# A two-block transformer kernel: rotated halves and doubled keys by transfers on GpSimd's queue, and a pair's transposed rows rounded in the pair's own row of the order

## The chip, the cores and the metric

One NeuronCore of one Trainium2 chip runs the whole program once. The metric is the device time of that execution in microseconds (us); less is better. The engines are TensorE (PE), VectorE (DVE), ScalarE (ACT), GpSimd (POOL) and SyncE (SP). Each works through its own list of instructions in order, and semaphores tie the lists together.

## The reference, cut to what matters

Two blocks follow one another on 256 tokens of width 1024, in fp32. The change lies in the second block, which runs two layers over a context stream (c) and a main stream (x). In each layer a stream is projected, and four branches are computed from the projection: a Fourier mix, a convolution, grouped-query attention (gqa) and differential attention (diff). Their outputs are gated, summed and projected, and a feed-forward part follows. What the change touches:

```python
def rope(x, cos, sin):
    half = x.shape[-1] // 2
    x1, x2 = x32[..., :half], x32[..., half:]
    return concatenate([x1 * cos - x2 * sin, x2 * cos + x1 * sin])

def diff_attend(q, k, v, lam):          # 4 heads, two maps each, width 64; v of width 128
    p = softmax(einsum("bhmqd,bhmkd->bhmqk", q, k) * DIFF_QK_DIM ** -0.5)
    w = p[:, :, 0] - lam * p[:, :, 1]
    return einsum("bhqk,bhkd->bhqd", w, v)

def gqa_attend(q, k, v):                # 8 query heads of width 64 on 2 key heads
    p = softmax(einsum("bhgqd,bhkd->bhgqk", q, k) * HEAD_DIM ** -0.5)
    return einsum("bhgqk,bhkd->bhgqd", p, v)
```

The main stream's queries and keys (of both attentions) are rotated with `rope`; the context's are not. The main stream attends to 512 keys (its own 256 and the context's), the context to its own 256. In the second layer the context only gives keys and values.

## The kernel before, in words

**Dense parts.** Activations are held transposed, 128 channels by 256 tokens. A weight is loaded by SP in units of 1 MB into one of four slots of `raw`; ACT rounds a unit to `w_high` (line 432), DVE takes the rest `w_rest` (line 438), and PE makes three products for each pair of blocks (line 877: high by high, high by rest, rest by high). A unit of 256 columns is 48 products. `split_rest` of unit u+1 stands on DVE at the start of unit u's step, and `split_high` of unit u+3 on ACT.

**The passes.** Layer by layer the passes are c0, x0, c1 and x1. A full pass (c0, x0, x1) runs the units conv_u, conv_g, four, q, kv, dq, dk, dv, gate0 and proj0; then the attention diff, then gqa, between whose tasks the units gate1, proj1, gate3, proj3 and gate2 are filled in by quarters of 12 products; then the rest. The pass c1 has only kv, dk and dv. DVE runs the 31 taps of the convolution between its weight splits (`taps`).

**The rotation.** In x0 and x1 PE multiplies q, dq, dk and the normalised k with a constant matrix `swap` (`swap_halves`, line 1408), which puts the other half of each head, with its sign, into the PSUM tensor M. That is 4 + 4 + 4 + 1 products of 128x256 in fp32; each shows as two records in the profile. q's stand ahead of the unit dq, the others ahead of the units 0, 1 and 2 of gate0. DVE then does three operations (`rotate_q`, `rotate_d`, `rotate_k`): M times the sines, x times the cosines, and the sum. rotate_q stands in the step of dq's unit 0, the others in the steps of gate0's units 0, 2 and 3.

**The doubled keys.** gqa wants each key head on both halves of the partitions. `double_k` (line 1417) makes two products with a constant matrix `dup`; ACT copies M to `kdup` (`doubled_out`, line 1895). In c0, x0 and x1 this stands inside diff (PE ahead of task 10's end, ACT at task 11); c1's stands between conv_u and conv_g of x1.

**The attention diff.** It has 16 tasks: 4 heads, each of two halves of the queries (qt), each of two maps. The two tasks of a half are called a pair here: task 2j has map 0, and task 2j+1, the odd one, ends the pair. Rows of the order are counted by tasks. A task on DVE: `negative_max` (a reduce over the scores, line 2166), and `normalise` (lines 2179 to 2187), which for the odd task joins both maps into the pair's rows; on ACT: `exponentials` (line 1635). PE makes the scores of the next pair (`score_maps`, line 1048) and then transposes the pair's rows (`turn`, line 1059). ACT rounds the transposed rows (`turned_high`, line 1642), DVE takes their rest (`turned_rest`, line 2192), and after every second pair PE multiplies them with the head's values (`values`, by `product`, line 877). In the list before, ACT's and DVE's parts on the transposed rows stand one row later than the odd task: behind the exponentials of two rows on ACT, and behind normalise of the next task on DVE. The end of a filled-in unit (`unit_ended`: on ACT the gate's tanh, line 1600, and `w_high` of a later unit; on DVE `w_rest` or a merge) stands in the row after its last quarter; units end at tasks 3, 6, 9, 12 and 15. Between the rows stand parts of the convolution: on DVE conv_centre in row 1, conv_mean_square in row 7, conv_scale (lines 2632 and 2634) in row 9, conv_split in row 11; on ACT conv_squares in row 2, conv_sqrt in row 8, conv_silu in row 10, and `head_square` (line 1981) in rows 13 and 15, for which PE's `head_sums` (line 1483) waits in row 14.

**GpSimd.** In the attentions POOL takes the rests of the operands q, k and v (line 850), each when ACT has rounded it. Earlier it issues a few transfers for the modulation (line 618).

Of the kernel before, what the change touches and what calls it, by code (L numbers as in the profile page):

```python
# [175 lines left out]
def build(nc, t, out, consts):  # L176
    ctx = ExitStack()
    with ctx:
# [61 lines left out]
        gate = sb("gate", [P, DC, T])  # L240

# [75 lines left out]
        def s5a(i):  # L317
# [76 lines left out]
        qk_sq, qk_sum, qk_ms, qk_root, qk_n, qk_rot, d_rot, kd_dup, kd_dupc = [  # L394
            sem(x) for x in ("qk_sq", "qk_sum", "qk_ms", "qk_root", "qk_n", "qk_rot", "d_rot",
                             "kd_dup", "kd_dupc")]
        qn_sum, qn_root = sem("qn_sum"), sem("qn_root")
        sq_added = sem("sq_added")
        on_sq, on_sum, on_ms, on_root = sem("on_sq"), sem("on_sum"), sem("on_ms"), sem("on_root")
# [68 lines left out]
        HID_OF = {"": 0, "c0": 1, "x0": 2, "x1": 3}  # L468
        DVE_CHUNKS = HC
# [298 lines left out]
        def _(pool):  # L768
# [74 lines left out]

            for key in TASKS:
                for at in range(-1, len(TASKS[key])):
# [13 lines left out]
        def _(pe):  # L859
# [490 lines left out]
            for num, (p, l, s) in enumerate(PASSES):  # L1350
# [6 lines left out]
                def fourier_heads():  # L1357
# [3 lines left out]
                    if nf:  # L1361
                        pe.wait_ge(kd_dupc, num)
# [25 lines left out]
                def turn_v():  # L1388
# [3 lines left out]
                    if rx is not None:  # L1392
                        pe.wait_ge(d_rot, 4 * rx + 1)
# [4 lines left out]
                def square_sums():  # L1398

                    if rx is not None:  # L1400
                        pe.wait_ge(d_rot, 4 * rx + 1)
# [3 lines left out]
                def swap_halves(src, n, bank):  # L1405

                    for c in range(n):
                        ins = mm(M[:, bank + c // 2, c % 2 * T:(c % 2 + 1) * T], swap[:, :], src[:, c, :], start=True, stop=True)
                    ins.then_inc(qk_rot, 1)

                def double_k(num, h, dst):

                    if PASSES[num][0] in ROPE_OF:
                        pe.wait_ge(d_rot, 4 * ROPE_OF[PASSES[num][0]] + 4)
                    pe.wait_ge(qk_n, num + 1)
                    pe.wait_ge(consts_in, 16 * 5)
                    mm(dst, dup[:, h, :], qk[:, HC, :], start=True, stop=True).then_inc(kd_dup, 1)

                def swap_q():
                    pe.wait_ge(qn_root, nf + 1)  # L1420
                    swap_halves(qk, HC, 2)

                def swap_dq():
# [1359 lines left out]
```

## Time and profile before

| | us |
|---|---|
| median of 3 runs | 2302.46 |
| lowest and highest of them | 2292.53, 2309.43 |
| the profiled execution, its own time | 2302.88 |
| its span in the profile | 2300.9 |
| granted TensorE clock, mean | 0.979 |

The span is what the profile's times count from and to; the execution's own time is 1.98 us longer. All durations below come from this one execution. "Busy" of PE is time with a product in flight, so it doesn't say that PE ran at its peak. PEclk 1.00 is 2.4 GHz, 0.50 is 1.2 GHz.

### The profile page before, as it was taken

How to read it: one execution, taken by the hardware profiler on the slowest of the kernel's cores; microseconds unless marked ns; L12 is line 12 of the kernel's file. 1: busy time of each engine (PE TensorE's matmuls, PEld its weight loads, DVE VectorE, ACT ScalarE, POOL GpSimd, SP SyncE). 2: the span in 40 equal slices, each digit the busy share in tenths (PEclk: the TensorE clock that was granted, in tenths of full speed). 3: DMA queues.
4: the chain of work that ended last, by engine and by line, in shares of the span. 5: the costliest groups of instructions: out<-in, count | busy, mean ns of one | idle time of the engine just before them, and what ended most of it. 6: DMA issues, size and time to landing. Idle time of an engine off the chain costs nothing.

```text
span 2300.9 us, 41539 instructions
## 1 busy us (share of the span) xinstructions
PE 2149.9 (93%) x17057; PEld 2010.5 (87%) x17057; DVE 1591.7 (69%) x2093; ACT 1009.6 (44%) x1198; POOL 260.5 (11%) x237
## 2 busy tenths in 40 slices
PE   8899999899999989999999879999999987999998
PEld 6675897799999878899999768999999986888998
DVE  7987656556588677655588868665567986866554
ACT  4112546443444554443453455443444445544332
POOL 3762004100100110000100210000010011000000
PEclk9999999999999999999999989999999998999999
DMA  7678675565655433565655323455555432335562
GB/s 247 240 275 317 239 252 203 173 197 183 201 176 169 129 104 116 170 196 184 205 171 165 111 73 100 155 167 183 201 166 174 147 129 73 102 119 165 183 201 74
DMA packets 290483, 393.07 MB, mean 171 GB/s; under 512 B 8518, under 2 KB 256669, under 8 KB 283677
## 3 DMA queue, kind: packets, MB, share of 16 engines
q1 hardware_dynamic: 285620, 383.53, 50.8%
q10 hardware_dynamic: 3624, 6.31, 0.8%
q8 instruction: 111, 1.82, 0.3%
q0 software_dynamic: 1088, 1.10, 0.3%
q14 instruction: 40, 0.32, 0.0%
HBM read 387.66 MB, written 3.15 MB: 170 GB/s over the span
## 4 chain that ended last, share of the span: by engine, by line
PE 79%; DVE 11%; ACT 4%; issue 3%; DMA 2%; POOL 0%; SPq 0%; DVEq 0%; ACTq 0%; POOLq 0%
PE L L877 64%; PE M L877 3%; DVE w_rest L438 3%; PE L L1138 2%; PE L L1124 2%; ACT w_high L432 1%; PE L L1151 1%; PE M L1374 1%; DVE work L2688 1%; DMA raw<-in_w_ada 1%; DVE m L2053 1%; DVE n_rest L2062 1%; DVE soft L2166 1%; PE L L1207 1%; DVE work_r L2192 1%
## 5 line engine op out<-in xcount | busy, mean ns | idle before, releaser
L877 PE MATMUL L<-n_high,w_high 128*128 128x256 f32 x3360 | 952.3, 283 | 25.0 <-DVE n_rest L2062 7.6
L877 PE MATMUL L<-n_rest,w_high 128*128 128x256 f32 x3360 | 936.4, 279 | 0.0
L877 PE MATMUL L<-n_high,w_rest 128*128 128x256 f32 x3360 | 936.3, 279 | 0.0
L438 DVE TENSOR_TENSOR w_rest<-raw,w_high 128x2048 fp32r<-128x2048 f32 x293 | 677.1, 2313 | 222.9 <-PE L L877 214.6
L432 ACT ACTIVATE w_high<-raw 128x2048 fp32r<-128x2048 f32 x293 | 561.1, 1916 | 345.2 <-PE L L877 306.0
L877 PEld LDWEIGHTS L<-n_high,w_high 128*128 128x128 f32 x3360 | 637.3, 190 | 45.7 <-issue 35.9
L877 PEld LDWEIGHTS L<-n_rest,w_high 128*128 128x128 f32 x3360 | 636.1, 189 | 0.7
L877 PEld LDWEIGHTS L<-n_high,w_rest 128*128 128x128 f32 x3360 | 635.9, 189 | 0.0
L877 PE MATMUL L<-hid_high,w_high 128*128 128x256 f32 x768 | 215.3, 280 | 3.1 <-DVEq L2489 3.1
L877 PE MATMUL L<-hid_high,w_rest 128*128 128x256 f32 x768 | 214.3, 279 | 0.0
L877 PE MATMUL L<-hid_rest,w_high 128*128 128x256 f32 x704 | 196.5, 279 | 0.0
L877 PEld LDWEIGHTS L<-hid_high,w_high 128*128 128x128 f32 x768 | 144.9, 189 | 4.6 <-issue 4.5
L2584 DVE SCALAR_TENSOR_TENSOR work<-work,tapc 128x256 f32<-128x256 f32 x360 | 147.1, 477 | 1.0 <-DVE m L2116 1.0
L835 POOL TENSOR_TENSOR m<-m 128x512 f32<-128x512 f32 x25 | 43.3, 1734 | 898.4 <-ACT m L1560 897.6
L877 PEld LDWEIGHTS L<-hid_high,w_rest 128*128 128x128 f32 x768 | 144.3, 188 | 0.0
L877 PE MATMUL L<-b_high,w_high 128*128 128x256 f32 x432 | 127.5, 295 | 13.1 <-DVE gate L2116 9.3
L877 PEld LDWEIGHTS L<-hid_rest,w_high 128*128 128x128 f32 x704 | 133.2, 189 | 0.1
L2486 DVE TENSOR_TENSOR gate<-gate,L 128x512 f32<-128x512 f32 x44 | 30.2, 687 | 142.8 <-PE L L877 142.8
L877 PE MATMUL L<-b_rest,w_high 128*128 128x256 f32 x432 | 124.2, 288 | 0.0
L877 PE MATMUL L<-b_high,w_rest 128*128 128x256 f32 x432 | 124.1, 287 | 0.0
L877 PEld LDWEIGHTS L<-b_high,w_high 128*128 128x128 f32 x432 | 85.9, 199 | 18.6 <-issue 18.0
L877 PEld LDWEIGHTS L<-b_rest,w_high 128*128 128x128 f32 x432 | 85.9, 199 | 0.3
(417 smaller groups left out, 2736.5 us busy)
## 6 DMA issues: line engine op xcount, KB each, us to landing
raw<-in_w_in SPq DMA_DIRECT2D x116, 1024.0 KB, 5.5
raw<-in_w_ffn SPq DMA_DIRECT2D x99, 1024.0 KB, 5.3
raw<-in_w_ada SPq DMA_DIRECT2D x32, 1024.0 KB, 6.4
raw<-in_w_out SPq DMA_DIRECT2D x16, 1024.0 KB, 4.9
raw<-in_w_gate SPq DMA_DIRECT2D x11, 1024.0 KB, 5.3
raw<-in_w_up SPq DMA_DIRECT2D x11, 1024.0 KB, 5.4
raw<-in_w_down SPq DMA_DIRECT2D x11, 1024.0 KB, 4.9
work<-in_w_ada SPq DMA_DIRECT2D x8, 1024.0 KB, 7.2
```

Of the source, the lines that this page charges most:

```text
L432: nc.scalar.activation(w_high[:, u.first % 4, :], raw[:, u.first % 4, :], ACT.Copy).then_inc(high_ready, 1)
L438: nc.vector.tensor_tensor(w_rest[:, u.first % 2, :], raw[:, u.first % 4, :], w_high[:, u.first % 4, :].bitcast(F32), ALU.subtract).then_in ...
L835: link(nc.gpsimd.tensor_tensor(first, first, m[:, 2 * b:2 * b + 2, :].rearrange("p a t -> p (a t)"), ALU.add))
L877: ins = mm(dst, a, b, start=first and i == 0, stop=last and i == 2, skip_group_check=skip)
L1124: ins = mm(bank[:, o * T:(o + 1) * T], w[:, c, o * P:(o + 1) * P], acts[:, c, :], start=c == 0, stop=c == DC - 1)
L1138: ins = mm(bank[:, a * T:(a + 1) * T], acts[:, c, a * P:(a + 1) * P], w[:, c, :], start=c == 0, stop=c == DC - 1)
L1151: ins = mm(L[32 * q:32 * q + 2, 2, :], silu_c[:, kc, :], raw[:, early_slot(i), q * 512:(q + 1) * 512], start=kc == 0, stop=kc == 7, skip_g ...
L1207: ins = mm(L[32 * r:32 * r + 32, 3, 0:T], CT[:, i, 4 * d + c, 32 * r:32 * r + 32], z[:, r, :], start=k == 0, stop=k == 3, skip_group_check ...
L1374: ins = mm(M[:, c // 2, c % 2 * T:(c % 2 + 1) * T], y1[:, c, a, k * P:(k + 1) * P], dft256[:, k, a, :], start=i == 0, stop=i == 3)
L2053: V.scalar_tensor_tensor((m if dst is None else dst)[:, c, :], h[:, c, :], gain(c), rstd[:, :] if root is None else root, ALU.mult, ALU.mu ...
L2486: V.tensor_tensor(hh, sg, L[:, k2, :], ALU.mult).then_inc(dve_step, 1)
L2584: V.scalar_tensor_tensor(acc[:, c, :], conv_in[:, c, bass.ds(k, T)], tapc[:, l, bass.ds(4 * k + c, 1)], acc[:, c, :], ALU.mult, ALU.add).t ...
```

## The change

1. The products with `swap` and `dup` are gone from PE, and with them ACT's `doubled_out` and the load of `dup`. GpSimd issues transfers from SBUF to SBUF instead. For a rotation, four transfers of 32 partitions each bring the other halves into `halves`, the two halves of the tensor m, which is free between the pass's norm and the merge of proj0. For doubled keys, four transfers of 64 partitions write `kdup`. All of these stand on POOL's queue ahead of the operands' rests of the pass's diff; c1's doubled keys stand ahead of x1's.
2. Plain halves have no sign, so the sines get it once, in c0 (`signed_sines`: a reduce of `swap` and a multiplication of 128x256). DVE's three operations for a rotation stay in their places; their operands are now all in SBUF, and they wait on the transfers (`half_in`).
3. In diff, turned_high and turned_rest stand in the odd task's own row, and unit_ended stands in even rows only, for the two rows before it. gqa and the first block's attention keep their order.

```diff
+            def other_halves(i, dst, x):
+                for b in range(4):
+                    pool.dma_start(dst[32 * b:32 * (b + 1)], x[32 * (b ^ 1):32 * (b ^ 1) + 32]).then_inc(half_in[i], 16)
+            def rotation_operands(p, rx):
+                evacuated(pool, p + "q")
+                other_halves(0, halves[0], qk[:, 0:HC, :])
+                evacuated(pool, p + "dq")
+                other_halves(1, halves[1], dq)
+                evacuated(pool, p + "dk")
+                pool.wait_ge(d_rot, 4 * rx + 1)
+                other_halves(2, halves[0], t1[:, 0:HC, :])
+                pool.wait_ge(qk_n, NUM_OF[p] + 1)
+                pool.wait_ge(d_rot, 4 * rx + 2)
+                other_halves(3, halves[1][:, 0:1, :], qk[:, HC:HC + 1, :])
+            def doubled_keys(p):
+                pool.wait_ge(qk_n, NUM_OF[p] + 1)
+                if p in ROPE_OF:
+                    pool.wait_ge(d_rot, 4 * ROPE_OF[p] + 4)
+                at = T * PASSES[NUM_OF[p]][2]
+                for h in range(2):
+                    for a in range(2):
+                        pool.dma_start(kdup[HEAD * a:HEAD * (a + 1), h, at:at + T], qk[HEAD * h:HEAD * (h + 1), HC, :]).then_inc(kd_in, 16)
             for key in TASKS:
+                if key[2:] == "diff":
+                    if key == "x1diff":
+                        doubled_keys("c1")
+                    if key[:2] in ROPE_OF:
+                        rotation_operands(key[:2], ROPE_OF[key[:2]])
+                    doubled_keys(key[:2])
...
-                    cols_linear(p + "gate0", before={0: swap_dq, 1: swap_dk, 2: swap_k})
+                cols_linear(p + "gate0")
```

On ACT, in the rows of diff and ahead of gqa:

```diff
-                    if i and tasks[i - 1]["whole"]:
-                        turned_high(tasks[i - 1])
-                    for name, k in ended_at(key, i - 1):
-                        unit_ended(name, k)
+                    if kind_of(key) == "diff":
+                        if x["whole"]:
+                            turned_high(x)
+                        for at in () if i % 2 else (i - 2, i - 1):
+                            for name, k in ended_at(key, at) if at >= -1 else ():
+                                unit_ended(name, k)
...
-                act.wait_ge(kd_dupc, num + 1)
+                act.wait_ge(kd_in, 64 * (num + 1))
```

On DVE, in the rows of diff and in the rotations:

```diff
-                        for y in tasks[i + 1:i + 3] if i % 2 else ():
-                            negative_max(y)
+                        if x["whole"]:
+                            for y in tasks[i + 1:i + 3]:
+                                negative_max(y)
+                            turned_rest(x)
...
+                def rotate(i, x, other, dst):
+                    dve.wait_ge(half_in[i], 64 * (rx + 1))
+                    w = x.shape[1]
+                    link(V.tensor_tensor(other, other, bc(1, w), ALU.mult))
+                    link(V.tensor_tensor(x, x, bc(0, w), ALU.mult))
+                    V.tensor_tensor(dst, x, other, ALU.add).then_inc(d_rot, 1)
```

ACT's list in x0diff, rows 7 and 8, before (1635 is exp, 1642 turned_high, 1600 and 432 the end of a unit, 1968 conv_sqrt):

```order
L1635 ACTIVATE work,soft<-M,soft 128x512 [waits probs_T,neg_max]
L1600 ACTIVATE gate<-L 128x512 [waits unit_done,merged]
L432 ACTIVATE w_high<-raw 128x2048 [waits unit_done,landed2]
L1635 ACTIVATE work,soft<-M,soft 128x512 [waits probs_T,neg_max]
L1642 ACTIVATE work_r<-L 128x4x128 [waits probs_T]
L1968 ACT_TABLE_LOAD
L1968 ACTIVATE rstd<-rstd 128x256 [waits conv_n]
```

And the same place after, where 1617 is exp (the first row holds those of tasks 7 and 8), 1624 turned_high, 1582 and 435 the end of the unit and 1953 conv_sqrt:

```order
L1617 ACTIVATE work,soft<-M,soft 128x512 [waits probs_T,neg_max] x2
L1624 ACTIVATE work_r<-L 128x4x128 [waits probs_T]
L1617 ACTIVATE work,soft<-M,soft 128x512 [waits probs_T,neg_max]
L1582 ACTIVATE gate<-L 128x512 [waits unit_done,merged]
L435 ACTIVATE w_high<-raw 128x2048 [waits unit_done,landed2]
L1953 ACT_TABLE_LOAD
L1953 ACTIVATE rstd<-rstd 128x256 [waits conv_n]
```

turned_high moved from behind the end of the unit and the second exp to ahead of both.

DVE's list at the same place before (2166 is negative_max, 438 the weights' rest, 2628 conv_mean_square, 2179 to 2187 normalise, 2192 turned_rest):

```order
L2166 TENSOR_REDUCE soft<-M 128x1 [waits scores] x2
L438 TENSOR_TENSOR w_rest<-raw,w_high 128x2048 [waits unit_done,high_ready]
L2628 TENSOR_SCALAR rstd<-M 128x256 [waits conv_stc]
L2179 RECIPROCAL soft<-soft 128x1 [waits expd]
L2183 TENSOR_SCALAR work<-work,soft 128x512 [waits dve_step]
L2192 TENSOR_TENSOR work_r<-L,work_r 128x4x128 [waits probs_T_high,dve_step]
L2179 RECIPROCAL soft<-soft 128x1 [waits expd]
```

And after (2150 is negative_max, 2176 turned_rest, 2622 conv_mean_square, 2163 to 2171 normalise, 441 the weights' rest):

```order
L2150 TENSOR_REDUCE soft<-M 128x1 [waits scores] x2
L2176 TENSOR_TENSOR work_r<-L,work_r 128x4x128 [waits probs_T_high]
L2622 TENSOR_SCALAR rstd<-M 128x256 [waits conv_stc]
L2163 RECIPROCAL soft<-soft 128x1 [waits expd]
L2167 TENSOR_SCALAR work<-work,soft 128x512 [waits dve_step]
L441 TENSOR_TENSOR w_rest<-raw,w_high 128x2048 [waits unit_done,high_ready,dve_step]
L2163 RECIPROCAL soft<-soft 128x1 [waits expd]
```

turned_rest moved ahead of conv_mean_square and of the next normalise, and the weights' rest from row 7 to row 8.

POOL's list in x0 after, from the norm's squares to diff's first rests (851 is a rotation's transfers, 874 the doubled keys', 888 a rest); before, line 888's rows followed the norm's directly:

```order
L840 TENSOR_TENSOR m<-m 128x256 [waits pool_step]
L851 DMA m<-work 32x1024 [waits bank_free2,bank_free3,bank_free1,bank_free0]
L851 DMA m<-work 32x1024 x3
L851 DMA m<-work 32x1024 [waits bank_free2,bank_free3,bank_free1,bank_free0]
L851 DMA m<-work 32x1024 x3
L851 DMA m<-work 32x1024 [waits bank_free3,bank_free2,d_rot,bank_free1,bank_free0]
L851 DMA m<-work 32x1024 x3
L851 DMA m<-work 32x256 [waits d_rot,qk_n]
L851 DMA m<-work 32x256 x3
L874 DMA kv<-work 64x256 [waits d_rot,qk_n]
L874 DMA kv<-work 64x256 x3
L888 TENSOR_TENSOR hc_r<-kv,hc_r 128x512 [waits op_high] x2
L888 TENSOR_TENSOR work_r<-work,qd_r 128x256 [waits op_high]
```

Twenty transfers stand on POOL between the norm and diff's first rest, each four behind its own waits.

## Rows read from the trace of the kernel before

**Rows 1.** The page, part 1: busy us (share of the span), instructions.

```profile
PE 2149.9 (93%) x17057; PEld 2010.5 (87%) x17057; DVE 1591.7 (69%) x2093; ACT 1009.6 (44%) x1198; POOL 260.5 (11%) x237
```

**Rows 2.** Windows: start:end, length, then each engine busy (count), PEclk, DMA share, GB/s.

```profile
1180.00:1286.00 106.00, 106.00 (x846) 104.03 (x845) 96.36 (x144) 45.95 (x48) 2.28 (x1) 1.00 0.54 169
766.00:828.00 62.00, 50.17 (x360) 45.70 (x358) 40.98 (x86) 37.15 (x75) 8.81 (x12) 0.92 0.32 103
1286.00:1364.00 78.00, 59.12 (x399) 52.13 (x397) 55.15 (x93) 43.75 (x76) 13.27 (x13) 0.91 0.26 82
1873.00:1951.00 78.00, 58.34 (x397) 51.48 (x396) 54.90 (x92) 43.42 (x75) 12.80 (x12) 0.91 0.25 82
1326.00:1330.00 4.00, 4.00 (x20) 4.00 (x20) 1.06 (x2) 1.89 (x4) 0.74 (x1) 0.50 0.59 205
```

**Rows 3.** Timeline of PE in x0 before dq: start us, us, engine, line, operation.

```profile
1212.68 1.89 PE L1408 MATMUL M<-work,swap 128*128 128x256 f32 x8
1214.22 0.47 PE L877 MATMUL L<-n_high,w_high 128*128 128x256 f32 x1
```

**Rows 4.** Chain that ended last, in order of time: start us, us, what.

```profile
1264.15 22.63 PE L L877 x192
```

**Rows 5.** Timeline of PE in x0diff; in brackets the idle time before and its releaser.

```profile
1319.68 0.66 PE L1059 MATMUL L<-ident,work 128*128 128x128 f32 x4
...
1325.58 0.79 PE L877 MATMUL M<-work_r 128*128 128x256 f32 x2 [3.87 <-DVE work_r L2192]
...
1332.24 0.66 PE L1059 MATMUL M<-ident,work 128*128 128x128 f32 x4
...
1342.31 0.90 PE L1059 MATMUL L<-ident,work 128*128 128x128 f32 x3 [3.54 <-DVE work L2187]
...
1354.78 1.24 PE L1483 MATMUL M<-work,ones 128*128 128x256 f32 x4 [2.52 <-ACT work L1981]
...
1360.10 0.60 PE L1059 MATMUL L<-ident,work 128*128 128x128 f32 x4
```

**Rows 6.** Timeline of ACT in x0diff.

```profile
1320.51 0.69 ACT L1635 ACTIVATE work<-M,soft 128x512 f32<-128x512 f32 x1 [4.58 <-DVE soft L2166]
...
1321.67 1.91 ACT L432 ACTIVATE w_high<-raw 128x2048 fp32r<-128x2048 f32 x1
...
1324.13 0.60 ACT L1642 ACTIVATE work_r<-L 128x512 fp32r<-128x512 f32 x1
```

**Rows 7.** Timeline of DVE in x0diff.

```profile
1319.79 1.29 DVE L2166 TENSOR_REDUCE soft<-M 128x1 f32<-128x512 f32 x2 [1.95 <-PE M L1048]
1320.99 2.28 DVE L438 TENSOR_TENSOR w_rest<-raw,w_high 128x2048 fp32r<-128x2048 f32 x1
...
1324.84 0.69 DVE L2192 TENSOR_TENSOR work_r<-L,work_r 128x512 fp32r<-128x512 f32 x1 [0.64 <-ACT work_r L1642]
...
1325.88 0.75 DVE L2187 SCALAR_TENSOR_TENSOR work<-work,soft 128x512 f32<-128x512 f32 x1
...
1333.55 1.74 DVE L2632 RECIPROCAL rstd<-rstd 128x256 f32<-128x256 f32 x1
1335.33 2.05 DVE L2634 SCALAR_TENSOR_TENSOR work<-work,cols,rstd 128x256 f32<-128x256 f32 x4
```

**Rows 8.** Waits of PE in c0diff: us in total, times, longest us.

```profile
PE M L877 <- DVE work_r L2192: 4.5, 3, 2.9
```

**Rows 9.** Timeline of POOL: eight transfers issued one after another.

```profile
233.69 4.03 POOL L618 DMA_DIRECT2D ada_rows<-rope  x8 [44.40 <-ACTq L1715]
```

**Rows 10.** DMA issues on the POOL queue: line, count, KB each, us to landing.

```profile
ada_rows<-rope POOLq DMA_DIRECT2D x24, 2.0 KB, 4.5
...
s5z<-in_s_b_im POOLq DMA_DIRECT2D x1, 256.0 KB, 11.6
```

**Rows 11.** Timeline of DVE in x0 while gate0 runs on PE: two rotations.

```profile
1254.59 1.22 DVE L2617 TENSOR_TENSOR work<-work 128x1024 f32<-128x1024 f32 x1
...
1272.12 0.42 DVE L2608 TENSOR_TENSOR work<-M,rope 128x256 f32<-128x256 f32 x1
```

More of the change, by code:

```diff
@@ L468, in build @@
         HID_OF = {"": 0, "c0": 1, "x0": 2, "x1": 3}
+        NUM_OF = {p[0]: i for i, p in enumerate(PASSES)}
         DVE_CHUNKS = HC
@@ L1398, in square_sums @@
                 def square_sums():
-                    if rx is not None:
-                        pe.wait_ge(d_rot, 4 * rx + 1)
                     pe.wait_ge(qk_sq, num + 1)
                     mm(M[:, 2, 0:T], pair_ones[:, :], t2[:, HC, :], start=True, stop=True).then_inc(qk_sum, 1)
[L1405 to L1423, printed above, removed]
-                    evacuated(pe, p + "dq")
-                    pe.wait_ge(branch_ready, 2 + 4 * nf + 1)
-                    swap_halves(dq, HC, 0)
-                def swap_dk():
-                    evacuated(pe, p + "dk")
-                    pe.wait_ge(qk_ms, num + 1)
-                    pe.wait_ge(v_ready, num + 1)
-                    swap_halves(t1, HC, 2)
-                def swap_k():
-                    pe.wait_ge(qk_n, num + 1)
-                    pe.wait_ge(d_rot, 4 * rx + 2)
-                    swap_halves(qk[:, HC:HC + 1, :], 1, 0)
                 if full:
@@ L1916, in _ @@
                                                            L[:, k % 4, :].rearrange("p (a t) -> p a t", a=2), ACT.Copy), beside)
-                    out_to(p + "conv_g", t1, ACT.Sigmoid, beside={0: lambda: doubled_out(num - 1, 2)} if p == "x1" else {})
+                    out_to(p + "conv_g", t1, ACT.Sigmoid)
                     out_to(p + "four", oT)
@@ L2662, in _ @@
                 linear(p + "kv", beside={0: lambda: taps(9, 3)})
-                linear(p + "dq", beside={0: lambda: (taps(12, 4), q_scales(), rotate_q() if rx is not None else None), 1: lambda: taps(16, 2)})
+                linear(p + "dq", beside={0: lambda: (taps(12, 4), q_scales(), rotate_q() if rx is not None else signed_sines()), 1: lambda: taps(16, 2)})
                 linear(p + "dk", beside={0: lambda: (v_out(), mean_squares(), fourier_split(), taps(18, 1)), 1: lambda: taps(19, 2)})
@@ L2670, in _ @@
                 if rx is not None:
-                    linear(p + "gate0", beside={0: lambda: rotate_d(0, dq, dq), 1: lambda: taps(24, 2),
-                                                2: lambda: rotate_d(1, t1[:, 0:HC, :], kdT[:, :, 0:T]),
+                    linear(p + "gate0", beside={0: rotate_dq, 1: lambda: taps(24, 2),
+                                                2: rotate_dk,
                                                 3: lambda: (rotate_k(), taps(26, 1))})
```

95 lines of the change are left out of this document (40 added, 55 removed).

## The prediction

> **What bounds the kernel now.** I read the page's busy shares first: PE is busy for 93% of the span and no other engine for more than 69% [rows 1], so what PE is spared counts, if PE isn't waiting there already. The windows say where it waits. In the dense part of x0 PE is busy for all 106.0 us, at full clock, and DVE for 96.4; there an operation less on PE is time less. In the three stages of diff PE is idle: 62.0 - 50.2 = 11.8 us in c0, 78.0 - 59.1 = 18.9 in x0, 78.0 - 58.3 = 19.7 in x1, and the clock falls to a mean of 0.91 to 0.92 [rows 2]. Neither DVE (55 of 78) nor ACT (44) is full either, so these stages are bound by a chain through three queues, not by one engine's work. The timelines show that chain in x0diff [rows 5 to 7]: PE transposes pair 3 at 1319.68, and multiplies with the values at 1325.58, after 3.87 us of idle. The transposed rows lay in PSUM from 1320.3, but ACT's rounding of them began at 1324.13, since the end of a unit (w_high alone 1.91 us) and another exp stood ahead of it; DVE's rest followed at 1324.84. After that idle time PE ran at the lower level, 1.2 GHz: 0.50 from 1326 to 1330 [rows 2].
>
> **The change part by part.**
>
> *The swap products.* Eight records, four products, hold PE from 1212.68 to 1214.22, 1.54 us [rows 3]. A pass has three such groups and a single product, for which I take a quarter, 0.39 us: 5.0 us. That is slightly much, as the single one fills its pipeline worst; I take 4.9. Two passes: 9.8 us. It lies in the stretch where PE is never idle, so all of it counts if DVE keeps up: DVE idles 106.0 - 96.4 = 9.6 us there [rows 2], more than the 4.9.
>
> *The doubled keys on PE.* c1's two products, 4 records or 0.8 us, stand in the dense part of x1: 0.8 us gained. The other three pairs of products stand in row 10 of diff, ahead of a wait of 3.54 us in x0 [rows 5]: nothing. ACT's doubled_out was one copy a pass; its share is in the working of diff below.
>
> *DVE's rotations.* They remain three operations of the same shapes, read from SBUF and not from PSUM; before, the third, with both operands in SBUF, took 1.22 us [rows 11], which is what I take for all: 0. The nearest row for signed_sines (128x128 and 128x256) is the 0.42 us of a 128x256 product [rows 11]: below 0.9 us, once, in DVE's idle time: 0. If that cover were gone, 0.9.
>
> *The transfers.* POOL issues eight small ones in 4.03 us, 0.5 each [rows 9]. The trace has no transfer from SBUF to SBUF; on POOL's queue 2 KB landed after 4.5 us, 256 KB after 11.6 [rows 10], among the loads of the start. So a group of four takes between 4 x 0.5 + 4.5 = 6.5 and 4 x 0.5 + 11.6 = 13.6 us; I take 6.5 for the k's 32 KB pieces. The tightest use is k: issued when rotate_dq ends (1254.59 + 1.22 = 1255.8), used at 1272.12 [rows 11], 16.3 us later. Without the swaps of dk and k this shrinks by 1.54 + 0.39 to 14.4. It is hidden at both ends; q, dq and dk have more. The wait stands on DVE, and behind it stand taps and the next unit's w_rest, for which PE would wait. doubled_keys follows on POOL when k is rotated (1272.12 + about 1.3 = 1273.4) and issues until 1275.4; behind it on POOL stand the rests for diff's first scores, which ACT feeds only after proj0's first unit. Nothing is late. The waits of ACT on kd_in come tens of us after the landing.
>
> The Trainium skill says of four such transfers (DMA: Bandwidth & Descriptors, Rules for kernel authors) that transfers to disjoint partitions serialise, and gives (Anatomy of one DMA) about 2.0 us each plus bytes over 436 GB/s. By it a group of 128 KB pieces would need an estimated 4 x 2.3 = 9.2 us; this would lie inside 14.4 too, and the sum stays.
>
> *The order of diff.* Worked through x0diff by these rows, in before's clock. The reduces begin at 1319.79, exp of task 8 at 1320.51; the next thing on ACT began 0.68 later, at 1321.19 (from there to 1324.13 stand a tanh, w_high and exp 9). Now that next thing is turned_high: 1321.2 to 1321.8 (0.60). DVE's turned_rest (0.69, starting 0.1 later): 1321.9 to 1322.6. So values start at 1322.65 and not at 1325.58 [rows 5 to 7]: 2.9 us.
>
> From there: a product takes 22.63 / 192 = 0.118 us at full clock [rows 4], values and a quarter (24) end at 1325.5, the next scores (0.9) at 1326.4. DVE does conv_mean_square, normalise 8 (0.3 + 0.7), w_rest (2.2, now here) and normalise 9 (1.1) until 1326.9. Pair 4 is transposed at 1326.9 and not at 1332.24 [rows 5]: 5.3 us, of which 2.4 come from the clock that didn't fall.
>
> Then DVE gives some back. In before conv_scale (1333.55 to 1337.38, rows 7) filled the time until ACT was done; now turned_rest stands ahead of it, and DVE waits for ACT. ACT's table loads and the square root leave exp 10 at 1328.3, turned_high ends at 1329.6, turned_rest at 1330.3; conv_scale 3.8, normalise 10 0.7, w_rest 2.2, normalise 11 1.1: 1338.2 for the pair that was transposed at 1342.31 [rows 5]: 4.1 us. PE then idles for about 5 us, more than the 3.54 before, and its clock falls here as before. Behind it ACT has no doubled_out (0.6): values of pair 5 4.6 us earlier. In row 13 head_square no longer stands behind w_high, so PE's wait of 2.52 us at 1354.78 goes: its products begin at 1348.5, 6.3 us earlier, and the two quarters behind run at full clock. Pair 7 is transposed at 1352.5 and not at 1360.10 [rows 5]: 7.6. The first half of the stage loses: there turned_rest makes DVE wait about 0.8 us in a row, with conv_centre behind it, and pair 3 comes 0.4 later. Sum for x0: 7.2. x1 has the same list and 19.7 us of idle: 7.2. c0 has half the keys and waits 4.5 us in total for the rests [rows 8]; scaled by its idle, 7.2 x 11.8 / 18.9 = 4.5.
>
> *Bounds of this term.* At most all of its waits go with the slow stretches: 10 us a stage, 30. Below nothing: if the 0.8 us of DVE's waiting decides in all 8 pairs of the 3 stages and no wait of PE goes, 19 us lost. I take 18.9, what the rows give.
>
> *Sum.* 9.8 + 0.8 + 7.2 + 7.2 + 4.5 = 29.5. Against the profiled execution, 2302.88 - 29.5 = 2273.4; the median of the runs is 0.4 below that execution, so 2273 us.
>
> **The rivals.**
>
> *Only the products go.* DVE's wait ahead of conv_scale, and PE's longer idle at pair 5, eat what the earlier values gave. For it speaks that DVE's chain from pair 4 to pair 5 is already the longest of the stage; against it that 2.9 us of wait in row 8 and 2.52 in row 14 go by queue order alone [rows 5, 6]. Time: 2302.5 - 10.6 = 2292.
>
> *Transfers that come late.* POOL's issues are slowed by DVE, or the weights' loads hold the pieces up. If k's four land 11 us later than the 14.4 allow, DVE stands in rotate_k, PE runs out of w_rest after about 3 us, and 8 us a pass are lost: 2273 + 16 = 2289. Against it: eight issues ran at 0.5 each [rows 9]. For it: no row has such a transfer. The Trainium skill has the mechanism (SBUF — State Buffer, Who interferes with whom): while DVE runs in a two-port mode, GpSimd can't write descriptors. The operations that stand on DVE beside k's issue, w_rest and taps, are of kinds that it doesn't name as two-port, and no run so far shows such a block.
>
> *The stage of diff gets slower.* turned_rest holds DVE in every pair, the reduces of the next pair's scores and normalise come behind it, and PE waits in more pairs as it did ahead of 1325.58 and 1342.31, with its clock at the lower level behind the wait [rows 2, 5]. It decides if ACT's turned_high starts more than 1.5 us behind the reduces' end, by any work that still stands ahead of it. Price: 19 us as above, and a fall of the clock in four more pairs of each stage at 2.4 us: 3 x 4 x 2.4 = 29. With the products' gain: 2302.5 - 10.6 + 48 = 2340. Against it: exp 8 is all that stands ahead of turned_high now.
>
> **How the numbers follow.** About 1% (23 us, 2279.4) is what a measurement of this kernel can tell from no change. Forecast 0.64, with a range of its own of 2262 to 2284; products only 0.18; late transfers 0.10; a slower stage 0.08. Of the forecast's 0.64 I put 0.04 above 2279.4, so faster by over 1%: 0.60; within 1%: 0.18 + 0.10 + 0.04 = 0.32; slower: 0.08. The range takes in the first two rivals: 2260 to 2294.
>
> **What would show it.** Right: no record of swap or dup, and the dense part of x0 about 4.9 us shorter with PE busy throughout; half_in ending no wait of DVE; in x0diff turned_high within 1 us of each odd row's first exp, the wait of 3.87 below 1.2, the one of 2.52 below 1.2, and the one of 3.54 longer, about 5; x0diff about 7 us shorter. Wrong: DVE idle for half_in; PE's clock at 0.50 in more stretches than before; DVE's waits on turned_high growing while PE's stay.

## The result: 1% less, and the profile after

The changed kernel takes 2279.6 us (median of 6 runs, 2276.2 to 2285.8) against 2301.9 for the kernel before: a ratio of 0.9904, interval 0.9884 to 0.9924, 22 us less. Measured again beside other runs of the kernel before, the same kernel took 2284.4 (0.9926, interval 0.9898 to 0.9954), 16 us less. The forecast was 2273, with 0.60 for a gain of over 1% and 0.32 for one within 1%, where both measurements lie.

The page of the kernel after, part 1, answers to [rows 1]; its profiled execution took 2285.8 us with a span of 2284.0.

```profile
PE 2138.4 (94%) x16989; PEld 2002.1 (88%) x16989; DVE 1593.5 (70%) x2095; ACT 1007.8 (44%) x1194; POOL 284.5 (12%) x285
```

The windows of the kernel after (columns as in [rows 2]): the dense part of x0, then diff in c0, x0 and x1, matched to the same instructions as before (the dense part by its last product, diff by its first score and its last values).

```profile
1177.30:1276.60 99.30, 99.30 (x820) 98.01 (x819) 95.54 (x144) 46.17 (x48) 11.95 (x22) 1.00 0.66 200
760.39:818.14 57.75, 46.63 (x354) 42.79 (x352) 41.73 (x86) 36.94 (x76) 9.31 (x12) 0.93 0.35 110
1277.50:1350.67 73.17, 56.70 (x388) 49.85 (x388) 56.72 (x93) 43.41 (x75) 14.01 (x12) 0.90 0.28 87
1856.61:1927.98 71.37, 54.05 (x390) 47.58 (x390) 55.63 (x92) 43.20 (x75) 13.50 (x13) 0.94 0.27 89
```

The dense part is 106.0 - 99.3 = 6.7 us shorter, with PE still busy throughout. The stages of diff are 4.3, 4.8 and 6.6 us shorter. With about 6 us in x1's dense part that is 6.7 + 6 + 15.7 = 28 us, more than the kernel gained. The rest must have been given back, and the windows just behind diff show where: from the last head's values (task 15) to gqa's first transposing, first of the kernel before, x0 and x1:

```profile
1362.11:1377.39 15.28, 12.90 (x94) 11.56 (x94) 11.19 (x17) 6.99 (x13) 4.28 (x4) 1.00 0.21 70
1949.43:1964.72 15.29, 12.91 (x93) 11.56 (x94) 11.20 (x17) 6.99 (x13) 4.30 (x4) 1.00 0.22 70
```

and the same stretches after:

```profile
1348.77:1367.97 19.20, 16.82 (x93) 15.40 (x94) 12.21 (x19) 6.72 (x13) 3.83 (x4) 0.73 0.22 73
1926.41:1947.24 20.83, 18.45 (x93) 16.67 (x94) 12.56 (x19) 6.71 (x13) 3.80 (x4) 0.67 0.17 64
```

The same 93 or 94 products, the same idle time of PE (2.4 us), but PE is busy for 16.8 and 18.5 us in place of 12.9: the granted clock was 1.00 here and is now 0.73 and 0.67, so it stood at its lower level (1.2 GHz) for over half of the stretch. That costs 3.9 and 5.5 us, in c0 1.0: 10.4 us in all.

PE's timeline in x0diff of the kernel after answers to [rows 5]: pair 3 transposed, its values, pairs 4 and 5 transposed, the head sums, pair 7 transposed, the last values, and the unit behind them.

```profile
1312.43 0.33 PE L1097 MATMUL L<-ident,work 128*128 128x128 f32 x1
...
1315.73 0.36 PE L915 MATMUL M<-work_r 128*128 128x256 f32 x1 [1.27 <-DVE rstd L2622]
...
1319.67 0.33 PE L1097 MATMUL M<-ident,work 128*128 128x128 f32 x1
...
1331.12 0.47 PE L1097 MATMUL L<-ident,work 128*128 128x128 f32 x1 [5.80 <-DVE work L2171]
...
1341.87 0.48 PE L1476 MATMUL M<-work,ones 128*128 128x256 f32 x1 [0.73 <-ACT work L1966]
...
1346.01 0.33 PE L1097 MATMUL L<-ident,work 128*128 128x128 f32 x1 [0.28 <-DVE work L2171]
...
1348.77 0.36 PE L915 MATMUL M<-work_r 128*128 128x256 f32 x1 [2.10 <-DVE work L2677]
...
1351.97 0.55 PE L915 MATMUL L<-b_high,w_high 128*128 128x256 f32 x1 [1.20 <-DVE gate L2100]
```

The wait of 3.87 us is 1.27 now, the one of 2.52 is 0.73, and the one ahead of pair 5 has grown from 3.54 to 5.80. The wait ahead of the last values has grown too, to 2.10. Before, it was 1.41:

```profile
1362.11 1.68 PE L877 MATMUL M<-work_r 128*128 128x256 f32 x12 [1.41 <-DVE work_r L2192]
```

ACT and DVE at pair 3 answer to [rows 6, 7], ACT first:

```profile
1313.26 0.69 ACT L1617 ACTIVATE work<-M,soft 128x512 f32<-128x512 f32 x1 [4.58 <-DVE soft L2150]
...
1313.94 0.59 ACT L1624 ACTIVATE work_r<-L 128x512 fp32r<-128x512 f32 x1
```

```profile
1312.53 1.29 DVE L2150 TENSOR_REDUCE soft<-M 128x1 f32<-128x512 f32 x2 [1.96 <-PE M L1086]
1314.56 0.69 DVE L2176 TENSOR_TENSOR work_r<-L,work_r 128x512 fp32r<-128x512 f32 x1 [0.74 <-ACT work_r L1624]
```

ACT rounds 0.68 us behind the odd row's first exp. DVE, in order, stands idle for 0.74 us until that is done, and normalise of the next pair, which could have run, stands behind it. The last pair does the same with 1.38 us:

```profile
1347.34 0.69 DVE L2176 TENSOR_TENSOR work_r<-L,work_r 128x512 fp32r<-128x512 f32 x1 [1.38 <-ACT work_r L1624]
1347.94 0.68 DVE L2677 TENSOR_SCALAR work<-M 128x512 f32<-128x512 f32 x1
```

Behind it stands head_means (L2677), for which PE waits its 2.10.

The transfers: POOL's issue of k's group, and the times from issue to landing in x0, each the median of one piece (128 KB: dq and dk; 64 KB: the doubled keys; 32 KB: k):

```profile
1251.94 1.97 POOL L851 DMA_DIRECT2D m<-work  x4 [15.42 <-DVE work L2600]
```

```profile
m<-work POOLq DMA_DIRECT2D x8, 128.0 KB, 2.9
kv<-work POOLq DMA_DIRECT2D x4, 64.0 KB, 3.3
m<-work POOLq DMA_DIRECT2D x4, 32.0 KB, 1.7
```

The median hides the last piece of a large group. For the 32 pieces of all rotations the trace has

```profile
DMA to landing us min/median/max: 1.7/2.9/7.1
```

The longest belong to last pieces: three of dq's four are there 3.9 us after the group's first issue, the fourth only after 8.5. dk's group takes 8.3 us in the same way, q's 8.6, k's, with its small pieces, 3.1.

DVE's waits from 1190 to 1276 name PE, ACT and DVE itself; no transfer ends one.

### The profile page after: what moved, and what is told of

Its sections match the earlier page's. It is cut to its first block, busy times and chain, and to the rows that moved or that the text cites. A ratio compares the mean times of both kernels' runs of the same rounds, so it can differ in the third digit from the quotient of the medians.

```text
span 2284.0 us, 41422 instructions
## 1 busy us (share of the span) xinstructions
PE 2138.4 (94%) x16989; PEld 2002.1 (88%) x16989; DVE 1593.5 (70%) x2095; ACT 1007.8 (44%) x1194; POOL 284.5 (12%) x285
## 4 chain that ended last, share of the span: by engine, by line
PE 77%; DVE 14%; ACT 3%; issue 3%; DMA 2%; POOL 0%; ACTq 0%; DVEq 0%; POOLq 0%
PE L L915 63%; PE M L915 3%; DVE w_rest L441 3%; PE L L1176 2%; PE L L1162 2%; PE M L1410 1%; DVE work L2682 1%; DVE m L2037 1%; PE L L1189 1%; DMA raw<-in_w_ada 1%; PE L L1245 1%; DVE work_r L2176 1%; DVE n_rest L2046 1%; DVE soft L2150 1%; ACT work_r L1624 1%
## 5 line engine op out<-in xcount | busy, mean ns | idle before, releaser
L915 PEld LDWEIGHTS L<-b_high,w_high 128*128 128x128 f32 x432 | 86.3, 200 | 18.7 <-issue 18.2
```

Of the source, the lines that this page charges most:

```text
L915: ins = mm(dst, a, b, start=first and i == 0, stop=last and i == 2, skip_group_check=skip)
```

## The experiments

Each stage of diff is measured in two parts, read from PE's timeline: *stage*, from its first score to the start of its last values, and *behind*, from there to gqa's first transposing. One profiled execution each; "sum" is against the kernel before.

| kernel | stage c0, x0, x1 | sum | behind c0, x0, x1 | sum | median us |
|---|---|---|---|---|---|
| before | 58.8, 73.7, 74.2 | 0 | 15.0, 15.3, 15.3 | 0 | 2301.9 |
| after | 54.6, 68.8, 67.5 | -15.7 | 16.0, 19.2, 20.8 | +10.4 | 2279.6 |
| after_again | 54.2, 67.6, 67.1 | -17.8 | 15.0, 20.8, 17.9 | +8.1 | 2284.4 |
| order_only | 55.2, 67.4, 67.8 | -16.3 | 16.1, 20.7, 19.2 | +10.3 | 2296.7 |
| transfers_only | 58.1, 73.6, 70.9 | -4.1 | 15.0, 16.7, 15.1 | +1.2 | 2286.7 |
| no_swap | 58.6, 71.7, 73.1 | -3.2 | 14.9, 15.4, 16.7 | +1.4 | 2291.2 |
| scale_first | 52.6, 66.9, 67.3 | -19.8 | 13.5, 19.2, 19.4 | +6.4 | 2284.1 |
| filled | 52.7, 66.7, 66.8 | -20.4 | 13.3, 16.6, 16.6 | +1.0 | 2272.3 |
| transfers_filled | 54.8, 69.0, 69.0 | -13.8 | 13.3, 16.7, 18.1 | +2.6 | 2279.5 |
| filled_gqa | 52.8, 67.3, 66.7 | -19.8 | 13.2, 16.7, 15.2 | -0.5 | 2262.2 |
| turns_only | 58.2, 72.7, 72.7 | -3.1 | 13.4, 16.9, 16.7 | +1.4 | 2294.4 |
| rest_behind | 54.2, 65.0, 64.3 | -23.1 | 14.8, 16.7, 15.1 | +1.0 | 2264.7 |
| rest_behind_gqa | 53.6, 64.5, 65.1 | -23.4 | 16.4, 18.2, 16.7 | +5.7 | 2265.3 |
| rest_behind_filled | 52.6, 64.5, 65.3 | -24.2 | 13.3, 15.4, 18.2 | +1.3 | 2263.6 |

The kernel before was run beside each group of kernels, with medians of 2301.9, 2300.9, 2298.8 and 2298.5; ratios below go by these runs, and between kernels of different groups the ratios are the safer comparison. In the table the kernel before stands with one execution. transfers_only and no_swap, which keep its order, have stages 4.1 and 3.2 us shorter, so some 3 to 4 us of each sum may belong to that execution and not to an order.

### The two parts of the change alone

transfers_only is the changed kernel with the row order of before on ACT and DVE:

```diff
-                        if x["whole"]:
-                            turned_high(x)
+                    if i and tasks[i - 1]["whole"]:
+                        turned_high(tasks[i - 1])
```

(and the same for turned_rest and unit_ended.)

> The changed kernel with the order of diff's rows as it was before the change: the halves and doubled keys still come by transfers. Theory A (the products spared bring all that they held, the new order of diff little): two dense stretches of about 5 to 6 us and 0.8 us for the doubled keys, so 11 to 12 us below the kernel before, 2290 us. Theory B (the forecast's sum holds for diff, and the transfers lose part of their gain, at the entrance of diff or elsewhere): 3 to 4 us below, 2298 us.

order_only is the kernel before with the new order alone, the same edit the other way round.

> The kernel before with nothing but the new order of diff's rows: swap and dup stay products. Theory A (diff's stages become shorter by 3 to 5 us each, as the trace after the change shows, and give most of it back behind row 15 of diff and in the first scores of gqa, where TensorE's clock is at the lower level for longer): 4 to 6 us below the kernel before, 2297 us. Theory B (the forecast's 18.9 us hold): 2283 us. In the trace A expects the wait ahead of pair 5's transposing at 5 to 6 us in all three stages, and more microseconds at the lower clock level from there to 40 us later than before.

Measured: transfers_only 2286.7 us, ratio 0.9932 (0.9908 to 0.9956); order_only 2296.7, ratio 0.9971 (0.9948 to 0.9994). The transfers give 15 us, the order 5; together 20. In every trace with the transfers the stretch of x0 that holds the swaps, from q's first product to the first of proj0's last unit, is 6.47 us shorter, and that of x1 5.6 to 5.9. Theory A's number for the order's time holds (the wait ahead of pair 5 is 4.8 to 4.9 us there, not 5 to 6); its 11 to 12 us for the transfers were too few by 3 us, within the spread of the executions. The order's stages are 16.3 us shorter and 10.3 of them come back right behind, as in the changed kernel.

### The products without the transfers

```diff
-                    for c in range(n):
-                        ins = mm(M[:, bank + c // 2, c % 2 * T:(c % 2 + 1) * T], swap[:, :], src[:, c, :], start=True, stop=True)
-                    ins.then_inc(qk_rot, 1)
+                    mm(M[:, bank, 0:32], swap[:, :], src[:, 0, 0:32], start=True, stop=True).then_inc(qk_rot, 1)
```

> The kernel before with each group of swap products cut down to one product of 32 columns, so that DVE rotates with whatever lies in the bank: the other halves of the rotated heads are left out of the computation. It has the gain of the products spared and none of the transfers. If the transfers are free, as the forecast says, the dense stretch of x0 is shorter by the same 6.5 us as in the changed kernel (less some tenths for the small products) and that of x1 by 5.5, since its doubled keys still are products: 12 us in all, 2290. If the transfers cost something (rival), these stretches are shorter than the changed kernel's by 1 us or more.

Measured: 2291.2, ratio 0.9955 (0.9935 to 0.9974); the two stretches are 6.78 and 6.17 us shorter, 0.3 us more than the most that the transfers give. That is no price of the transfers: behind each group of four, PE's products come 1.73 us earlier with them and 1.50 here, where a small product is left. The 0.3 come from a run of some 280 products ahead of gate0 that went at 113.4 ns each in this execution and at 117.8 in the others (x0; see the last section). So what is gained in the dense part is the products' time. At diff's entrance PE waits 2.1 us here, 1.7 before and 2.6 in most traces with the transfers; up to 0.5 us a pass may be lost there.

### PE's clock held by idle products

```diff
+            FILL = {("diff", 11): 10}
...
+                    for _ in range(FILL.get((kind_of(key), i), 0)):
+                        mm(turned_bank[x["group"] % 2][:, 0:T], ones[:, :], dft64[:, :], start=True, stop=True)
                     pe.wait_ge(probs, x["group"] + 1)
```

(and 4 such products ahead of the last head's wait for turned_rest.)

> The changed kernel with products that compute nothing of use in two of PE's waits of each diff stage: 10 of them (0.47 us each, 4.7 us) ahead of the transposing of pair 5, and 4 (1.9 us) ahead of the last head's values, both into a bank that is overwritten later. If it is the clock that takes back diff's gain (A), the granted clock stays at 1.0 from row 11 of diff into gqa, the units of 54 and 27 products behind the stage take 6.4 and 3.2 us as at full clock, and the kernel becomes 3 to 5 us a stage shorter: 2265 to 2271. If ACT's and DVE's chain decides whatever PE's clock is (rival), the time stays at 2280, or rises by the few tenths that a product stands in the way.

Measured: 2272.3 us, ratio 0.989 (0.9859 to 0.9922); 7 and 12 us below the changed kernel's two medians, 3 and 8 by the ratios, whose intervals overlap. The profiled execution, 2266.8 us, is the fastest of its six. So the time alone doesn't settle it; the traces are clearer. In x0 and x1 the stretch behind diff:

```profile
1337.05:1353.67 16.62, 14.23 (x93) 12.90 (x94) 12.47 (x19) 6.64 (x13) 3.80 (x4) 0.90 0.24 82
1910.47:1927.09 16.62, 14.23 (x93) 12.90 (x94) 12.49 (x19) 6.64 (x13) 3.80 (x4) 0.90 0.25 83
```

The clock is 0.90 in place of 0.73 and 0.67, 14.2 us of PE in place of 16.8 and 18.5, and the stages keep their gain: 20.4 less 1.0 (x0 and x1 are still 1.3 us longer behind diff than before, c0 is 1.7 shorter). In each stage the clock is 1.00 from pair 5 to the last values, where the changed kernel has 0.81 to 0.89. Pair 5 itself is transposed no earlier than without the idle products, 50.5 us after the first score in x0 (50.4 in x1 of the changed kernel), so ACT's and DVE's chain is as it was. PE did more work and these stretches became shorter: A holds for them, and the rival (the queues decide whatever the clock is) falls.

> The transfers with diff's order as before the change, and idle products in the waits of each diff stage: 7 ahead of the values of pair 3, 7 ahead of the transposing of pair 5, 4 ahead of the first head sums, which hold PE's clock in both places where it fell in the kernel before. If the clock takes back most of the order's gain (A): this order too gains from a held clock, some 2 us a stage, 2281; and against the filled version of the new order (2272.3) it shows what the order is worth when the clock is out of play: 9 us by this, 3 us a stage. If the new order itself is worth its forecast 18.9 us and only the clock hid it (rival): no gain from the products here, 2287, 14 to 15 us above the filled new order.

Measured: 2279.5, ratio 0.9901 (0.9874 to 0.9927), 7 us below transfers_only: the old order loses to the clock too. With the clock held in both, the new order is worth 2279.5 - 2272.3 = 7 us by the medians, and by the table -19.4 against -11.2: 8 us. By the ratios (0.9901 and 0.989, of different groups) it is 2.5 us, within the intervals.

> The filled version with 7 more products in gqa: 4 ahead of the transposing of task 6, where PE waits 2.4 us, and 3 in task 10, ahead of a wait of 2.0 us for a bank. Each of the five places where the clock still fell in gqa costs 1.7 us at most (3.4 us at half the clock); if a filled wait keeps the clock there too, 4 to 8 us below the filled version, 2265 to 2268. If these waits' clock falls anyway or the products stand in the way: 2272 or a little above.

```diff
+            FILL = {("diff", 11): 10, ("gqa", 6): 4}
```

Measured: 2262.2, ratio 0.9829 (0.9797 to 0.986), more than was expected: 10 us below filled, with an interval that lies below both of the changed kernel's. gqa, from its fifth transposing to its last values, is 2.6 us shorter than before in x0 and 2.5 in x1, where filled has it 0.3 and 0.5 longer; these are 5.9 of the 10, and c0 has 1.5 more.

### The queue of DVE

scale_first runs conv_scale ahead of turned_rest in row 9:

```diff
                                 negative_max(y)
+                            if i in early:
+                                early[i]()
                             turned_rest(x)
```

> The changed kernel with DVE's conv_scale ahead of turned_rest in row 9 of diff, so that it fills DVE's wait for ACT (1.2 us in the trace). If DVE's chain sets pair 5 (as the forecast says), the transposing of pair 5 comes 1.2 to 1.8 us earlier in each stage, the wait of 5.8 us falls to 4.0 to 4.6, and 3 to 5 us are gained in all: 2275 to 2277. If the gain is lost again behind it (rival: head sums and the clock), the wait is shorter and the time stays within 1 us of 2279.6.

Measured: 2284.1 (2279 to 2294), ratio 0.9931 (0.9906 to 0.9955): no gain in the time, where 3 to 5 us were expected. The wait ahead of pair 5 fell from 5.8 to 4.9, the stages are 2 to 4 us shorter than the changed kernel's, and 6.4 us were given back behind, as its rival has it. It takes DVE's wait away in one of eight pairs.

rest_behind puts DVE's turned_rest of every pair back behind the next row's first normalise (of the last pair, behind head_means); ACT's turned_high stays in its own row:

```diff
-                    if i and tasks[i - 1]["whole"] and kind_of(key) != "diff":
+                    if i and tasks[i - 1]["whole"]:
                         turned_rest(tasks[i - 1])
...
                                 negative_max(y)
-                            turned_rest(x)
```

> The changed kernel with DVE's turned_rest of a pair back behind the first normalise of the next row, while ACT's turned_high stays in the pair's own row. In the changed kernel DVE waits 0.7 us in each odd row for ACT's rounding; here normalise fills that time, and conv_scale starts right behind the reduces. If these waits are what the first half of diff loses (1.2 to 2.4 us a stage in the traces so far, where the forecast had 0.4), that half loses less than 0.5, the transposing of pair 5 comes 1 to 2 us earlier, and the kernel is 4 to 7 us shorter than the changed one: 2275 to 2278, from 2282 over both its calls. If PE's clock takes that back (rival): 2280 to 2284.

Measured: 2264.7 us (2262.5 to 2271.5), ratio 0.9866 (0.9841 to 0.989): 15 to 20 us below the changed kernel's medians, 9 to 14 by the ratios, more than the 4 to 7 expected. DVE at pair 3 in its trace:

```profile
1305.33 0.68 DVE L2150 TENSOR_REDUCE soft<-M 128x1 f32<-128x512 f32 x1
1305.93 0.41 DVE L2620 TENSOR_SCALAR rstd<-M 128x256 f32<-128x256 f32 x1
1306.26 0.16 DVE L2163 RECIPROCAL soft<-soft 128x1 f32<-128x1 f32 x1
1306.46 0.49 DVE L2167 TENSOR_SCALAR work<-work,soft 128x512 f32<-128x512 f32 x1
1306.98 0.69 DVE L2176 TENSOR_TENSOR work_r<-L,work_r 128x512 fp32r<-128x512 f32 x1
```

No wait is left at this pair: normalise (L2163, L2167) ran while ACT rounded. PE at pair 5 and at the last values:

```profile
1322.09 0.48 PE L1097 MATMUL L<-ident,work 128*128 128x128 f32 x1 [4.78 <-DVE work L2171]
...
1338.77 0.39 PE L915 MATMUL M<-work_r 128*128 128x256 f32 x1 [1.41 <-DVE work_r L2176]
```

Both waits are shorter (5.80 and 2.10 in the changed kernel); DVE's at the last pair is 0.86 in place of 1.38. Over the whole kernel DVE's waits on ACT's rounding, first of the kernel after, then of this one, are 55 and 34, with 20 us between them:

```profile
DVE work_r L2176 <- ACT work_r L1624: 62.7, 55, 3.2
```

```profile
DVE work_r L2176 <- ACT work_r L1624: 42.7, 34, 3.2
```

And behind diff in x0 and x1 this trace has

```profile
1338.77:1355.43 16.66, 14.28 (x94) 12.82 (x95) 12.87 (x19) 7.29 (x13) 4.27 (x4) 0.90 0.26 92
1910.04:1925.13 15.09, 12.71 (x93) 11.37 (x94) 11.46 (x17) 7.29 (x13) 4.27 (x4) 1.00 0.30 104
```

The stages are 23.1 us shorter than before and 1.0 came back in this execution; rest_behind_gqa, whose diff is the same, had 23.4 and 5.7.

> The same, with the idle products of the version that also fills gqa's waits (8 and not 10 of them ahead of pair 5, since its wait is shorter here). With the clock held the whole gain of the queues should stay: 4 to 7 us below that version's 2262, 2255 to 2258. If the waits of DVE didn't count: 2262.

Measured: 2263.6, ratio 0.9858 (0.9829 to 0.9888): no shorter than with either remedy alone (2262.2 and 2264.7), where 2255 to 2258 was expected. By the table, diff with what stands behind it is 19.4 us shorter than before in filled, 22.1 in rest_behind and 22.9 with both (the changed kernel: 5.3 and 9.7). That fits that DVE's waits and the lower clock cost for the most part the same time; with one execution each it isn't shown.

> The version with turned_rest behind the next row's normalise, with idle products in gqa's two waits alone (4 and 3) and none in diff. If diff's waits are short enough now for the clock (A), the fills there were worth nothing, and those in gqa give their 2.5 us in x0 and in x1 as in the profiles of the two versions that had them: 5 us below 2264.7, 2259 to 2260. If diff needs its fills too (rival): 2264 or above, as with fills in both.

Measured: 2265.3 (2255.9 to 2268.6), ratio 0.9834 (0.9807 to 0.9861); by its median no gain, by the interval a possible one. gqa was 2.7 and 2.5 us shorter in x0 and x1 here too, but 5.7 us came back behind diff. Whether gqa's fills pay on top stays open.

### The rounding without the move of the unit ends

turns_only leaves unit_ended in the rows where it stood before, odd ones too.

> The changed kernel with the ends of units (tanh, w_high, w_rest) where they stood before, in odd rows too; a pair's transposed rows are rounded in its own row. It separates the two parts of the new order. If the rounding alone makes the gain, the time stays at 2280 to 2284. If the move of the unit ends is needed too, since otherwise w_high (1.9 us) stands ahead of a pair's second exp, pairs come up to 2.5 us later in the rows where a unit ends, and 2 us a stage are lost: 2286 to 2290.

Measured: 2294.4, ratio 0.9989 (0.9969 to 1.0008), 8 us above transfers_only (13 by the ratios) and 10 to 15 above the changed kernel. So rounding in the pair's own row gains nothing by itself; it needs the end of a unit (tanh, w_high, w_rest) out of odd rows, where it stands ahead of the next row's exp and normalise. Where it loses against transfers_only the trace doesn't show: in its profiled execution (2288.3 us, among the fastest of twelve) diff and what stands behind it are 1 us longer.

### The same kernel again

> The changed kernel itself once more, beside the others of this call: 2279.6 us if nothing but the spread of the executions lies between two calls. Its profile tells what of the first one's 5.9 us lost behind c0 (175 us of products at 117.8 ns and not 113.3) and of the 5.7 us gained before c0 belongs to the kernel: if the spacing of products at full clock falls out anew in each execution, other stretches are at 117.8 ns this time; if it belongs to the change, the same.

Measured: 2284.4 (2281.7 to 2290.8). Stage and behind repeat to within 3 us each. The loss behind c0 doesn't: from c0's gqa to x0's q the first execution had lost 6.2 us against the kernel before, this one 1.6; what it was is in the last section. Nor does the gain ahead of c0's diff belong to the change: 5.6 us in the first execution, 3.0 in this one, and 3.2 in no_swap, whose instructions there are those of before.

The shortest kernels, filled_gqa (2262.2), rest_behind_filled (2263.6) and rest_behind (2264.7), beat both; rest_behind does so by moving one operation of DVE.

## Why the prediction was right, and where it wasn't

**Products: right, a fifth too small.** 9.8 us were forecast for the swaps; the two dense stretches give 6.47 + 5.64 = 12.1. In x0 PE's products behind each group of four come 1.73 us earlier and not 1.54, behind the single product 0.46 and not 0.39, and behind the swaps they follow one another at 113.3 ns and no longer at 117.8 (1.0 us in x0). c1's doubled keys gave their 0.8. What the forecast didn't have is the entrance of x0diff, where PE waits 2.58 us for POOL's first rests, 1.70 before. DVE's w_rest and POOL's second rest now run there at the same time and took 3.32 and 3.31 us; before, the second rest came behind w_rest, and they took 2.29 and 1.27. x1 of the same execution has the old times and a wait of 1.71.

**Transfers, rotations, sines: right in that nothing waits, wrong in a duration.** The three operations of q's, dq's and dk's rotations took 1.22 to 1.23 us each, as taken, and signed_sines 0.64, once. k's group was issued in 1.97 us and is there after 3.1, not 6.5. It had 12.8 us (issue 1251.94, use 1264.74), not the forecast's 14.4: from the end of dq's rotation to the use of k the stretch shrank by 3.0 us and not by 1.9, and the issue came 0.5 behind that end. The groups of 128 KB pieces take 8.3 to 8.6 us, within the forecast's 6.5 to 13.6. The Trainium skill (DMA: Bandwidth & Descriptors, Rules for kernel authors) has transfers to disjoint partition halves follow one another, and by its figures (Anatomy of one DMA) such a group takes an estimated 9.2 us. The trace comes near that in the sum, but not piece by piece: three of dq's four are there by 3.9 us. For k's small pieces, where the same figures give an estimated 4 x 2.1 = 8.3 us, it doesn't bear it out. The rival of late transfers didn't happen. Nor did the block that the Trainium skill describes (SBUF — State Buffer, Who interferes with whom): four issues took 1.94 to 2.06 us beside w_rest and taps.

**The order of diff: inside the stage nearly as forecast, behind it not.** turned_high follows the exp at once (0.68 us), and the three waits went nearly as said (1.27 where below 1.2 was said, 0.73, and 5.80 where it said about 5). From the first score, pair 4 was transposed at 39.7 us in x0, pair 5 at 51.2 and pair 7 at 66.1; the forecast's working gives 43.8 - 5.3 + 0.4 = 38.9, 50.2 and 64.5, before 43.8, 53.9 and 71.6. In x1, and in x0 of the second trace, these came at 39.0, 50.4 and 64.8. So the stages are 15.7 to 17.8 us shorter by three traces of this order, of 18.9 forecast (3 to 4 us of that may be the execution of before). Two steps of the working failed:

- The end of the account, and the clock. The forecast counted 2.4 us a stage for a clock that doesn't fall at 1326, noted that it would fall at pair 5, and ended at pair 7, as if what follows kept its speed. In fact the granted clock falls behind the last waits, where it stood at 1.00 in x0 and x1 before: 0.73 and 0.67. 8.1 to 10.4 us were given back there in all three traces with this order. filled shows that this is the clock: it leaves the queues as they are and keeps 19.4 of its 20.4 us. Why the clock falls there now and did not before is open.
- The last pair: "there turned_rest makes DVE wait about 0.8 us in a row ... and pair 3 comes 0.4 later". The wait was sized rightly (0.74), and in x1 and the other traces with this order pair 3 comes 0.5 us later. (In x0 of this execution it is 1.25, 32.48 from the first score and 31.22 before; what held it up there is open.) But the forecast counted this wait in the first half only. The last pair waits 1.38 with head_means behind, so PE's last wait grew from 1.41 to 2.10. rest_behind, which removes most of these waits, is 5 to 7 us shorter over the three stages.

Together 18.9 was forecast and 5 to 10 came, between the forecast and the first rival ("only the products go"), which expected nothing of this term. That rival had the place wrong: DVE's wait ahead of conv_scale and pair 5's wait were to eat the gain inside the stage. What the third rival had (DVE held in every pair, the clock lower behind the waits) was at work too, at a fraction of its price. Of the signs named as wrong in the forecast, one is seen in part: DVE waits on turned_high in more places (55 against 49), but not longer in all (62.7 us, 62.5 before). The other shows in time and not in number: from diff's first score to gqa's first transposing the clock was at its lower level for 58 us over the three stages, 41 before, in 9 stretches against 10. That the time came out within the forecast's range is in part luck: the products brought more than forecast, the order a third to a half. The second median, 2284.4, lies just beyond the forecast's own range (2262 to 2284).

## What to carry to other kernels

Counting how much earlier each step comes is not enough where waits remain: look at what stands behind the shortened stage too, since PE may run there at its lower clock (here 0.67 to 0.73 in place of 1.00), and a few idle products in the waits tell in one run whether that is so. When work is moved up on one engine, its consumer on another need not move up as far: leave between them an operation that could run meanwhile (here normalise), or an in-order engine waits in nearly every round. And of an order change in two parts, one alone can be worth nothing.

## What was not expected of the hardware

At a granted clock of 1.00 PE's chains of 256-column products run at one of two spacings and mostly keep it until PE next waits. In the feed-forward part behind c0, from 990 to 1090 us, the kernel before issued

```profile
990.00:1090.00 100.00, 98.96 (x874) 98.79 (x873) 58.58 (x49) 40.15 (x28) 0.00 (x0) 1.00 0.58 192
```

and the kernel after, with the same instructions there,

```profile
990.00:1090.00 100.00, 98.93 (x840) 98.76 (x839) 55.04 (x45) 37.14 (x26) 0.00 (x0) 1.00 0.57 185
```

98.96 us / 874 = 113.2 ns against 117.8. Over that part (959 to 1124 us) it cost the profiled execution of the changed kernel 5.8 us. In after_again this part ran at 113.3 up to 1080 us and another, around 1550 us, at 117.8; so there it falls out anew in each execution. That runs of one kernel lie 10 us apart would fit it, but wasn't tested. In x0 behind the swap products, 117.8 came in both traces that have them whole (before and order_only), and 113.3 in the others; but in x1 of the first changed execution 117.8 came without them. What decides between the two was not tried.
